# Fetching the rows of each token's earliest expert picks during the last expert steps

## The chip, the cores and the metric

The kernel runs on one core of one Trainium2 chip. The metric is the time of one launch in microseconds. The engines are TensorE (PE, matrix products), VectorE (DVE), ScalarE (ACT), GpSimd (POOL) and SyncE (SP). In this kernel SP computes nothing: it waits on semaphores and issues DMAs, one after the other in program order.

## What is computed

A trunk of two layers over 512 latent tokens and 256 context tokens of width 1024, all in fp32. Each layer mixes tokens (layer 0: gated linear attention beside windowed attention; layer 1: latent attention) and then runs a mixture of experts. Layer 0 sends all 768 tokens (six tiles of 128) through it, layer 1 the 512 latent tokens (four tiles). The part that matters here, cut from the reference:

```
_, idx = lax.top_k(jnp.where(emask, sel, -jnp.inf), TOP_K)      # 8 of 64 experts per token
w = w / jnp.sum(w, axis=-1, keepdims=True) * ROUTED_SCALE
...
hid = jax.nn.silu(xb @ w_g[e]) * (xb @ w_u[e])                  # per expert, hidden size 256
return (hid @ w_d[e]) * wt[:, None]
...
routed = jnp.zeros_like(h).at[buf_tok].add(yb)                  # 8 rows per token, weighted, added
shared = (jax.nn.silu(h @ ws_g) * (h @ ws_u)) @ ws_d            # one shared expert for all tokens
return shared + routed
hl = hl + gt_f * rmsnorm(fl, g_ffn_post[l])
```

## The kernel before, in words

**Routing** (`route`). VectorE picks eight experts per token, sorts the experts by size and writes tables for the other engines into the tile `blocks` (which expert is loaded when, after how many steps a place of the weight ring is free, how many steps there are). Each pick gets a slot: a step and a row in it. `d8` holds each token's eight picks sorted by a code that grows with the step, the latest first.

**Expert steps** (`experts`). A step handles 128 rows: 96 of one expert and 32 of another. GpSimd gathers the rows (L1957), VectorE turns them (L2207), TensorE computes gate and up (L2028) and down (L2044), ScalarE and VectorE read the two halves of the result, and GpSimd scatters 128 result rows to `rows_y` in HBM (L1971), at place token x 8 + pick. Weights of 3 MB per expert go through `ring`, five places of 6144 columns; SP issues their loads in a fixed order. Layer 0 has at least 58 steps, layer 1 at least 52 (`STEADY`); TensorE's loop over steps is unrolled by four and written for up to 128 and 108 steps (`MOST`), so that after the last step TensorE runs through the groups of four that are not needed.

**The combination after the steps.** This is where most of the change lies.
- SP loads the shared expert's down weights into place 0 (L1928) once its last user is done, waits until all results are in HBM (`all_stored`), and fetches for each tile and each pick a block of 128 x 1024 values (512 KB) from `rows_y` into one of twelve buffers `got` (L1938). The order is `seq`: tiles 0 and 1 in turn, picks 0 to 7, then tiles 2 and 3, and in layer 0 tiles 4 and 5. So there are 48 fetches in layer 0 and 32 in layer 1. Fetch j+12 needs the buffer of fetch j: SP waits for `taken` (TensorE is through with it) or `added` (VectorE is).
- TensorE computes the shared down product of two tiles (L2105), then adds three or four weighted picks of each by a product with a diagonal matrix of weights (`choice`, L2114), picks 0, 2 and 5, or 0, 2, 4 and 6 for the last two tiles. Then come the next two tiles, once ScalarE has copied the results out.
- VectorE multiplies and adds the other picks (L2298, L2302), adds TensorE's part (L2309), and after the root of the mean square (ScalarE, L2170 and L2172) finishes the tile (L2281 to L2289).

The twelve buffers lie in ring places 2 to 4, which the last steps still use; the diagonal weights lie in place 1.

Of the kernel before, what the change touches and what calls it, by code (L numbers as in the profile page):

```python
# [15 lines left out]
I32 = mybir.dt.int32  # L16
# [4 lines left out]
P = 128  # L21
# [1348 lines left out]
PAIRS_AT, LAST_AT, LAST_BUT_ONE_AT, STORED_AT, STEADY_AT = (2 * NE + i for i in range(5))  # L1370
# [19 lines left out]
def route(tr, layer, vT, picks, tiles, ring, xg, s_hT, s_sg, gu_landed, down_landed):  # L1390
# [6 lines left out]
    with Phase(nc) as ph:  # L1397
# [33 lines left out]
        cols = ph.sb("cols", [P, 3])  # L1431
        total = ph.sb("total", [REST + 1, 2])
# [19 lines left out]
        rows = ph.ps("rows", [3, P])  # L1452
# [7 lines left out]
        tokens_done, repeated = ph.sem("tokens"), ph.sem("repeated")  # L1460
        cols_set, rows_done, rows_set = ph.sem("cols_set"), ph.sem("rows_done"), ph.sem("rows_set")
# [3 lines left out]
        with ph.block() as block:  # L1465
# [21 lines left out]
            def _(pe):  # L1487
# [93 lines left out]
            def _(dve):  # L1581
# [134 lines left out]
                for at, m, a in ((PAIRS_AT, 1.0, 0.0), (LAST_AT, 2.0, -1.0), (LAST_BUT_ONE_AT, 2.0, -2.0), (STORED_AT, 16.0, -16.0)):  # L1716
                    nc.vector.tensor_scalar(rest_row[:, at:at + 1], total_i[REST:REST + 1, 1:2], m, a, ALU.mult, ALU.add)
                dve.wait_ge(rows_done, 1)
                nc.vector.tensor_copy(tr.blocks[0:3, 0:P], rows[:]).then_inc(rows_set, 1)
# [34 lines left out]
                link(nc.vector.tensor_copy(at_row[:], row_i[:]))  # L1754

# [15 lines left out]

                dve.wait_ge(repeated, 1)
# [4 lines left out]
def experts(tr, layer, cat, ring, xg, picks, tiles, s_hT, s_sg, gu_landed, down_landed):  # L1777
# [15 lines left out]
    seq = [(n + i, k) for n in range(0, n_t, 2) for k in range(TOPK) for i in range(2)]  # L1793
# [4 lines left out]
    by_pe = [j for j, (n, k) in enumerate(seq) if k in for_pe[n]]  # L1798
# [3 lines left out]
    with Phase(nc) as ph:  # L1802
# [24 lines left out]
        room = ring[:, 2:5, :].rearrange("p s n -> p (s n)").rearrange("p (i n) -> p i n", n=D)  # L1827
        got = [room[:, i, :] for i in range(BUFS)]
        fs, sq, h_sq = [room[:, BUFS + i, :] for i in range(2)], room[:, BUFS + 2, :], room[:, BUFS + 3, :]
        post = room[:, BUFS + 4:BUFS + 6, :]  # L1830
# [5 lines left out]
        weigh = ring[:, 1, 0:len(weighed_at) * P].rearrange("p (x m) -> p x m", m=P)  # L1836
# [8 lines left out]
        def table(eng, at, low, high):  # L1845
            return eng.value_load(tr.blocks[REST:REST + 1, at:at + 1], min_val=low, max_val=high)
# [20 lines left out]
        with ph.block() as block:  # L1867
            @block.sync
            def _(sp):
# [60 lines left out]
                y = tr.rows_y.rearrange("(t p k) n -> t p k n", p=P, k=TOPK)  # L1930
# [72 lines left out]
            def _(pe):  # L2003
# [87 lines left out]
                wd = ring[:, 0, 0:2 * D].rearrange("p (k n) -> p k n", k=2)  # L2091
# [872 lines left out]
```

## Time and profile before

| | us |
|---|---|
| median of 3 runs (2602.4 to 2618.84) | 2609.04 |
| the profiled execution | 2585.11 |
| its span in the profile | 2583.1 |

| engine | busy us | share of the span |
|---|---|---|
| PE | 2308.9 | 89% |
| DVE | 1081.3 | 42% |
| POOL | 722.2 | 28% |
| ACT | 440.8 | 17% |

The expert steps of layer 0 run from about 703 to 1347 us, its combination to about 1433 us; those of layer 1 from about 1909 to 2517 us, its combination to the end of the span. The DMA engines moved 634.92 MB, 246 GB/s in the mean. A busy PE is no measure of PE at its peak. The profiled execution is 23.9 us shorter than the median of the runs.

### The profile page before, as it was taken

Reading aid. Unit: us, or ns where it says so; the run is one execution under the profiler, and the core shown is the slowest. Engines: PE = TensorE matmul, PEld = TensorE weight load, DVE = VectorE, ACT = ScalarE, POOL = GpSimd, SP = SyncE. Lnnn points to the kernel's source line nnn. Section 1 sums busy time; section 2 is a strip of 40 time slices with the busy share of each in tenths; the row PEclk is TensorE's granted clock in tenths of the full one; section 3 lists DMA queues with packets and bytes.
Section 4 is the critical chain, followed back from the end, with each engine's and each line's share of the span. In section 5 each row is a group of like instructions: output and inputs, shape, how many; then the busy total and the mean of one; then the engine's idle time right before and its main releaser. Section 6 shows DMA issues by size and latency. Waiting matters only on the chain. (4 is left out here: it accounts for less than half of the span.)

```text
span 2583.1 us, 42313 instructions
## 1 busy us (share of the span) xinstructions
PE 2308.9 (89%) x14794; PEld 962.7 (37%) x14795; DVE 1081.3 (42%) x2295; ACT 440.8 (17%) x994; POOL 722.2 (28%) x869
## 2 busy tenths in 40 slices
PE   6989887696899999999988799899589999999986
PEld 3554344543532333333323444554233232223222
DVE  3999375633642333333326412332453232332325
ACT  2221254321000000000011311331100000000012
POOL 0111102111244554545430000000135454454420
PEclk8999788898999999999999899999899999999998
DMA  8667001201589999999959310011169999999967
GB/s 302 213 211 261 20 1 49 72 33 64 194 334 405 386 413 412 408 391 381 382 226 391 107 42 0 1 66 41 64 259 365 412 409 380 410 398 386 360 277 303
DMA packets 152357, 634.92 MB, mean 246 GB/s; under 512 B 41628, under 2 KB 48392, under 8 KB 101952
## 3 DMA queue, kind: packets, MB, share of 16 engines
q1 hardware_dynamic: 97984, 496.11, 48.6%
q0 software_dynamic: 48656, 127.52, 13.6%
q10 hardware_dynamic: 5616, 10.04, 1.1%
q8 instruction: 52, 0.85, 0.1%
q14 instruction: 49, 0.40, 0.0%
HBM read 600.50 MB, written 65.13 MB: 258 GB/s over the span
## 5 line engine op out<-in xcount | busy, mean ns | idle before, releaser
L2028 PE MATMUL p_gu<-ring,p_xT 128*32 128x512 f32 (+1 forms) x7040 | 792.9, 603 | 32.2 <-DMA ring<-in_w_exp_up 24.5
L1957 POOL DMA_INDIRECT xg<-rows_x,p_idx x448 | 456.1, 1018 | 200.7 <-issue 106.8
L2028 PEld LDWEIGHTS p_gu<-ring,p_xT 128*32 128x32 f32 x7040 | 220.6, 111 | 520.2 <-issue 509.0
L2044 PE MATMUL p_y<-ring,p_hT 128*32 x3520 | 397.8, 592 | 2.4 <-DVE p_hT L2217 2.4
L2213 DVE TENSOR_TENSOR p_sg<-p_gu,p_sg 128x256 f32<-128x256 f32 x110 | 46.7, 425 | 556.6 <-ACT p_sg L2129 556.6
L2207 DVE STREAM_TRANSPOSE p_xT<-xg 128x1024 f32<-128x1024 f32 x112 | 231.7, 2069 | 13.1 <-DMA xg<-rows_x,p_idx 13.1
L2044 PEld LDWEIGHTS p_y<-ring,p_hT 128*32 128x32 f32 x3520 | 114.3, 110 | 264.7 <-issue 264.7
L2223 DVE COPY p_ys<-p_y 128x512 f32<-128x512 f32 x110 | 76.1, 692 | 294.9 <-PE p_y L2044 289.7
L2129 ACT ACTIVATE p_sg<-p_gu 128x256 f32<-128x256 f32 x110 | 42.1, 383 | 822.5 <-PE p_gu L2028 822.5
L1971 POOL DMA_INDIRECT rows_y<-p_ys,p_y_idx x110 | 113.1, 1028 | 97.0 <-POOL p_y_idx L1968 97.0
L2135 ACT COPY p_ys<-p_y 128x512 f32<-128x512 f32 x110 | 64.4, 585 | 342.7 <-PE p_y L2044 342.7
L1363 POOL TENSOR_TENSOR p_row<-p_tmp,p_mod_b 128x1024 f32<-128x1024 f32 x10 | 23.4, 2344 | 337.8 <-DVE p_tmp L1348 337.8
L1968 POOL COPY p_y_idx<-slot_pair 128x1 int32 (+1 forms) x110 | 20.3, 185 | 341.6 <-DVE p_ys L2223 341.6
L514 DVE SCALAR_TENSOR_TENSOR p_part<-decays,silu_c,p_part 128x256 f32<-128x256 f32 x273 | 111.3, 479 | 0.0
L486 PE MATMUL p_bank<-w_in_e,uT_e 128*128 128x512 f32 (+1 forms) x288 | 103.3, 518 | 0.0
L486 PE MATMUL p_bank<-uT_e,w_in_e 128*128 128x384 f32 x288 | 99.9, 503 | 2.3 <-PEq L135 2.3
L1276 PE MATMUL p_yb<-w_out_e,p_cT 128*128 128x512 f32 x192 | 83.8, 595 | 0.0
L514 DVE SCALAR_TENSOR_TENSOR p_part<-cat_e,silu_c,p_part 128x256 f32<-128x256 f32 x175 | 71.9, 479 | 0.0
L2051 PEld LDWEIGHTS p_hb<-ident,p_sg 128*128 128x128 f32 x220 | 34.6, 206 | 98.6 <-issue 90.5
L486 PEld LDWEIGHTS p_bank<-uT_e,w_in_e 128*128 128x128 f32 x288 | 54.8, 195 | 44.2 <-issue 7.9
L486 PEld LDWEIGHTS p_bank<-w_in_e,uT_e 128*128 128x128 f32 x288 | 52.7, 205 | 48.6 <-issue 48.1
L2114 PE MATMUL p_y<-ring 128*128 128x512 f32 x136 | 60.3, 596 | 6.1 <-DMA ring<-rows_y 6.1
(455 smaller groups left out, 2416.3 us busy)
## 6 DMA issues: line engine op xcount, KB each, us to landing
ring<-in_w_exp_gate SPq DMA_DIRECT2D x128, 1024.0 KB, 15.4
ring<-in_w_exp_up SPq DMA_DIRECT2D x128, 1024.0 KB, 20.9
ring<-in_w_exp_down SPq DMA_DIRECT2D x128, 1024.0 KB, 20.2
ring<-rows_y SPq DMA_DIRECT2D x80, 512.0 KB, 10.9
decays<-in_w_mod POOLq DMA_DIRECT2D x24, 1024.0 KB, 6.5
cat_e<-in_w_mod POOLq DMA_DIRECT2D x16, 1024.0 KB, 6.0
p_wmod<-in_w_mod SPq DMA_DIRECT2D x4, 2048.0 KB, 14.0
xg<-rows_x,p_idx POOLq DMA_INDIRECT x448
```

The costliest lines, as they stand in the source:

```text
L486: mm = nc.tensor.matmul(o, lhs, rhs, start=(k == 0), stop=(k == KD - 1))
L514: ins = nc.vector.scalar_tensor_tensor(acc, wm[sl % MBUF][:, k, :], c, acc, ALU.mult, ALU.add)
L1276: mm = nc.tensor.matmul(yb[n % 2][:, half * 512:(half + 1) * 512], cT[n % 2][:, k, :], w[:, k, half * 512:(half + 1) * 512], start=(k == 0 ...
L1957: nc.gpsimd.indirect_dma_start(out=xg[q][:, part * D // QUADS:(part + 1) * D // QUADS], out_offset=None, in_=tr.rows_x[:, :].rearrange("t ...
L1971: nc.gpsimd.indirect_dma_start(out=tr.rows_y[:, :], out_offset=bass.IndirectOffsetOnAxis(ap=y_idx[q][:, 0:1], axis=0), in_=ys[q][:], in_of ...
L2028: mm = nc.tensor.matmul(gu[q][rows, :], xT[q][:, k, rows], (mine if j else other)[:, :, k, :], start=(k == 0), stop=(k == KD - 1))
L2044: mm = nc.tensor.matmul(yb[half][rows, :], hT[q][:, k, rows], (mine if j else other)[:, k, cols], start=(k == 0), stop=(k == 1))
L2114: mm = nc.tensor.matmul(y_of[n % 2][:, half, :], weigh[:, weighed_at[n, k], :], got[j % BUFS][:, half * 512:(half + 1) * 512], start=False ...
L2135: nc.scalar.copy(ys[q][:, 512:D], yb[1]).then_inc(y_a, 1)
L2207: nc.vector.transpose(xT[q][:].rearrange("p k (q b) -> p q k b", q=QUADS), xg[q][:].rearrange("p (q f k) -> p q k f", q=QUADS, k=KD)).then ...
L2213: nc.vector.tensor_tensor(sg[q][:], gu[q][:, DE:2 * DE], sg[q][:], ALU.mult).then_inc(hid_ready, 1)
L2223: nc.vector.tensor_copy(ys[q][:, 0:512], yb[0]).then_inc(y_v, 1)
```

## The change

Fetches go in another order, start earlier and land elsewhere.

- Picks are taken from the other end of the sorted list: pick k of the new program is pick 7 - k of the old, so k = 0 is the token's earliest expert step.
- `seq` now begins with twelve fetches called `ahead`: picks 0 to 3 of tiles 0 and 1, picks 0 and 1 of tiles 2 and 3. The rest follows in the old order.
- The first twelve no longer wait for `all_stored`. They wait until the results of the latest step among them are stored (`early`, computed by new VectorE instructions and one TensorE product in the routing phase) and until their ring places are free (`freed`). `all_stored` is waited for ahead of fetch 13.
- The buffers lie in the order in which ring places fall free in the last steps: first the shared down weights and four buffers, then six, then two with the scratch tiles, then the post-norm weights and the diagonal weights. If there are more steps than `STEADY`, `over` makes SP wait for all of them.
- TensorE's order of work and the split of picks between TensorE and VectorE (by number k) stay as they are.

SyncE's instructions from the last weight loads on, layer 0, before. `p9_taken` and `p9_added` are TensorE and VectorE being through with a buffer; names of semaphores of earlier phases (`p1_...`, `p4_...`) stand for this phase's own where their numbers are used again, here `all_stored` as `p4_sinks`.

```order
L1928 DMA ring<-in_w_sh_down 128x2048 [waits p1_c_loaded,p1_h_loaded4,p1_w_loaded00]
L1938 DMA ring<-rows_y 128x1024 [waits p4_sinks]
L1938 DMA ring<-rows_y 128x1024 x11
L1938 DMA ring<-rows_y 128x1024 [waits p9_taken] x2
L1938 DMA ring<-rows_y 128x1024 [waits p9_added] x2
L1938 DMA ring<-rows_y 128x1024 [waits p9_taken] x2
L1938 DMA ring<-rows_y 128x1024 [waits p9_added] x4
L1938 DMA ring<-rows_y 128x1024 [waits p9_taken] x2
```

The same place in the changed program:

```order
L1951 DMA ring<-in_w_sh_down 128x2048 [waits p1_w_loaded00]
L1965 DMA ring<-rows_y 128x1024 [waits p4_probs_ready,p4_negated]
L1965 DMA ring<-rows_y 128x1024 x3
L1965 DMA ring<-rows_y 128x1024 [waits p1_w_loaded00]
L1965 DMA ring<-rows_y 128x1024 x5
L1965 DMA ring<-rows_y 128x1024 [waits p1_w_loaded00]
L1965 DMA ring<-rows_y 128x1024
L1965 DMA ring<-rows_y 128x1024 [waits p9_taken,p4_sinks]
L1965 DMA ring<-rows_y 128x1024 [waits p9_taken]
L1965 DMA ring<-rows_y 128x1024 [waits p9_added] x2
L1965 DMA ring<-rows_y 128x1024 [waits p9_taken] x2
```

The wait on `all_stored` moved behind twelve fetches, and three waits for ring places stand among them; the fetches behind wait for buffers as before, but the buffers hold other picks.

VectorE in the routing phase, just ahead of the tables' copy into `blocks`, before:

```order
L1713 TENSOR_TENSOR p_total<-p_turn_ends,p_lane_ends 1x1
L1714 TENSOR_SCALAR p_total_i<-p_total 1x1
L1715 TENSOR_SCALAR p_total_i<-p_total_i 1x1
L1717 TENSOR_SCALAR blocks<-p_total_i 1x1 x4
L1719 CAST blocks<-p_rows 3x128
```

and in the changed program:

```order
L1719 TENSOR_TENSOR p_total<-p_turn_ends,p_lane_ends 1x1
L1720 TENSOR_SCALAR p_total_i<-p_total 1x1
L1721 TENSOR_SCALAR p_total_i<-p_total_i 1x1
L1723 TENSOR_SCALAR blocks<-p_total_i 1x1 x4
L1725 TENSOR_SCALAR p_total<-p_total_i 1x1
L1726 TENSOR_TENSOR p_total<-p_total,p_total_i 1x1
L1727 TENSOR_SCALAR blocks<-p_total 1x1
L1729 CAST blocks<-p_rows 3x128
```

Three instructions on one value came in ahead of the copy for which SP's first weight loads wait.

The core of the diff:

```diff
@@ route, TensorE
-                nc.tensor.matmul(rows[:], cols[:], tr.ident[:], start=True, stop=True).then_inc(rows_done, 1)
+                nc.tensor.matmul(rows[:, 0:P], cols[:], tr.ident[:], start=True, stop=True).then_inc(rows_done, 1)
                 at = shared_part(at, here * KD - (n_t - 1) - at)
+
+                pe.wait_ge(latest_set, 1)
+                nc.tensor.matmul(rows[0:1, P:2 * P], latest[:, 4:5], tr.ident[:], start=True, stop=True).then_inc(latest_turned, 1)
@@ route, VectorE
+                link(nc.vector.tensor_scalar(over_at, total_i[REST:REST + 1, 1:2], float(STEADY[layer] // 2), 2.0, ALU.is_gt, ALU.mult))
+                link(nc.vector.tensor_tensor(over_at, over_at, total_i[REST:REST + 1, 1:2], ALU.mult))
+                nc.vector.tensor_scalar(rest_row[:, OVER_AT:OVER_AT + 1], over_at, 1.0, None, ALU.max)
                 dve.wait_ge(rows_done, 1)
...
                 link(nc.vector.tensor_copy(at_row[:], row_i[:]))
+                nc.vector.reduce_max(latest[:, 0:2], at_block[:, 0:2, TOPK - 4:TOPK], AX)
+                link(nc.vector.reduce_max(latest[:, 2:4], at_block[:, 2:4, TOPK - 2:TOPK], AX))
+                nc.vector.reduce_max(latest[:, 4:5], latest[:, 0:4], AX).then_inc(latest_set, 1)
...
                 nc.vector.tensor_copy(token[:], token_i[:]).then_inc(tokens_done, 1)
+                dve.wait_ge(latest_turned, 1)
+                link(nc.vector.reduce_max(newest[:], rows[0:1, P:2 * P], AX))
+                link(nc.vector.tensor_scalar(halves[:, 0:1], newest[:], 2.0, None, ALU.add))
+                link(nc.vector.tensor_scalar(halves[:, 1:2], newest[:], 1.0, 2.0, ALU.add, ALU.max))
+                link(nc.vector.tensor_scalar(halves[:], halves[:], 1, 4, ALU.logical_shift_right, ALU.logical_shift_left))
+                nc.vector.tensor_copy(tr.blocks[0:1, EARLY_AT:EARLY_AT + 2], halves[:])
                 dve.wait_ge(repeated, 1)
@@ experts
-    seq = [(n + i, k) for n in range(0, n_t, 2) for k in range(TOPK) for i in range(2)]
+    ahead = [(n, k) for k in range(4) for n in (0, 1)] + [(n, k) for k in range(2) for n in (2, 3)]
+    seq = ahead + [nk for nk in ((n + i, k) for n in range(0, n_t, 2) for k in range(TOPK) for i in range(2)) if nk not in ahead]
-    by_pe = [j for j, (n, k) in enumerate(seq) if k in for_pe[n]]
+    by_pe = [seq.index((n + i, k)) for n in range(0, n_t, 2) for k in for_pe[n] for i in range(2)]
@@ experts, SyncE
-                sp.wait_ge(y_done, entry(REST, FILLER_END_AT + filler_places[-1], 1, MOST[layer]))
-                for x in range(S2):
-                    fillers = len(range(x, NE - STEADY[layer], S2))
-                    sp.wait_ge(gu_landed[S1 + x], 32 * fillers + 32)
-                    sp.wait_ge(down_landed[S1 + x], 16 * fillers + 16)
-                sp.dma_start(ring[:, 0, 0:2 * D], dr["w_sh_down"][layer].rearrange("(p k) n -> p (k n)", k=2)) \
+                over = entry(REST, OVER_AT, 1, MOST[layer])
+                early = [table(sp, EARLY_AT + q, 16, 8 * MOST[layer], 0) for q in range(2)]
+                freed = [entry(FREED, STEADY[layer] - S1 + i, 1, MOST[layer]) for i in range(3)]
+                sp.wait_ge(y_done, over)
+                sp.wait_ge(y_done, freed[0])
+                sp.dma_start(room[0][:, 0:2, :].rearrange("p i n -> p (i n)"), dr["w_sh_down"][layer].rearrange("(p k) n -> p (k n)", k=2)) \
                     .then_inc(shared_landed, 16)
-                sp.wait_ge(all_stored, 2)
+                for q in range(2):
+                    sp.wait_ge(stored[q], early[q])
                 for j, (n, k) in enumerate(seq):
+                    if j in GOT_FROM[1:]:
+                        sp.wait_ge(y_done, freed[GOT_FROM.index(j)])
+                    if j == BUFS:
+                        sp.wait_ge(all_stored, 2)
                     old = j - BUFS
                     if old in by_pe:
                         sp.wait_ge(taken, by_pe.index(old) + 1)
                     if old in by_dve:
                         sp.wait_ge(added, by_dve.index(old) + 1)
-                    sp.dma_start(got[j % BUFS], y[tiles[n], :, k, :]).then_inc(fetched[j % BUFS], 16)
+                    sp.dma_start(got[j % BUFS], y[tiles[n], :, TOPK - 1 - k, :]).then_inc(fetched[j % BUFS], 16)
```

## Rows read from the trace of the kernel before

**Rows 1.** The chain that ended last, in order of time: start us, us, what.

```profile
2516.61 11.90 issue
2528.51 8.68 PE p_y L2105 x16
2537.19 10.30 PE p_y L2114 x24
2547.49 6.87 PE p_y L2105 x16
...
2556.11 9.98 DMA ring<-rows_y
2566.13 3.71 PE p_y L2114 x8
```

**Rows 2.** Timeline of TensorE, 1340 to 1440: start us, us, engine, line, operation.

```profile
1342.25 3.64 PE L2044 MATMUL p_y<-ring,p_hT 128*32 x32 [1.10 <-DVE p_hT L2217]
1360.17 9.17 PE L2105 MATMUL p_y<-ring,s_hT 128*128 128x512 f32 x16 [14.29 <-issue]
1369.18 10.46 PE L2114 MATMUL p_y<-ring 128*128 128x512 f32 x24
1379.48 7.03 PE L2105 MATMUL p_y<-ring,s_hT 128*128 128x512 f32 x16
```

**Rows 3.** Stretches: us, busy by engine, then PEclk, DMA share, GB/s.

```profile
1371.00:1420.00 49.00, 44.31 (x103) 19.06 (x102) 36.92 (x37) 10.89 (x17) 0.00 (x0) 1.00 1.01 393
2500.00:2521.00 21.00, 15.30 (x136) 4.62 (x132) 5.15 (x7) 5.88 (x18) 3.50 (x6) 1.00 0.08 29
2526.00:2566.00 40.00, 36.19 (x80) 15.68 (x80) 22.95 (x22) 6.08 (x9) 0.00 (x0) 0.93 1.01 390
```

**Rows 4.** Timeline of SyncE's DMA queue, layer 1, in narrow stretches.

```profile
2489.54 0.34 SPq L1928 DMA_DIRECT2D ring<-in_w_sh_down  x1
2521.59 6.12 SPq L1938 DMA_DIRECT2D ring<-rows_y  x12
...
2538.94 3.75 SPq L1938 DMA_DIRECT2D ring<-rows_y  x5
...
2556.11 2.99 SPq L1938 DMA_DIRECT2D ring<-rows_y  x4
```

**Rows 5.** Timeline of SyncE's DMA queue, layer 0.

```profile
1371.09 3.75 SPq L1938 DMA_DIRECT2D ring<-rows_y  x5
...
1388.26 0.32 SPq L1938 DMA_DIRECT2D ring<-rows_y  x1
```

**Rows 6.** Fetches' line: issue to landing, at 1371 alone, then all of layer 1.

```profile
DMA to landing us min/median/max: 3.7/3.7/3.7
...
DMA to landing us min/median/max: 4.0/10.3/15.1
```

**Rows 7.** TensorE's waits, 1371 to 1421, then 2529 to 2571: total us, times, longest.

```profile
PE p_y L2114 <- DMA ring<-rows_y: 4.7, 3, 2.8
...
PE p_y L2114 <- DMA ring<-rows_y: 1.4, 1, 1.4
```

**Rows 8.** VectorE: last additions of layer 0, first product and last additions of layer 1.

```profile
1419.21 5.03 DVE L2302 SCALAR_TENSOR_TENSOR p_xT<-ring,w,p_xT 128x1024 f32<-128x1024 f32 x4
...
2530.62 0.75 DVE L2298 TENSOR_SCALAR p_xT<-ring,w 128x1024 f32<-128x1024 f32 x1 [13.25 <-DMA ring<-rows_y]
...
2566.12 5.06 DVE L2302 SCALAR_TENSOR_TENSOR xg<-ring,w,xg 128x1024 f32<-128x1024 f32 x4
```

**Rows 9.** VectorE in the routing phase of layer 0, timeline.

```profile
653.87 0.14 DVE L1715 TENSOR_SCALAR p_total_i<-p_total_i 1x1 int32<-1x1 int32 x1
654.04 0.32 DVE L1717 TENSOR_SCALAR blocks<-p_total_i 1x1 int32<-1x1 int32 x4
...
685.90 0.75 DVE L1773 TENSOR_SCALAR slot_row<-p_tab,p_quad 128x512 int32<-128x512 f32 x1 [1.25 <-PE p_tab L1549]
```

**Rows 10.** The page, costliest groups: one row of the expert steps.

```profile
L2213 DVE TENSOR_TENSOR p_sg<-p_gu,p_sg 128x256 f32<-128x256 f32 x110 | 46.7, 425 | 556.6 <-ACT p_sg L2129 556.6
```

More of the change, by code:

```diff
@@ L1369 @@
 FILLER_AT, FILLER_END_AT = 0, NE
-PAIRS_AT, LAST_AT, LAST_BUT_ONE_AT, STORED_AT, STEADY_AT = (2 * NE + i for i in range(5))
+PAIRS_AT, LAST_AT, LAST_BUT_ONE_AT, STORED_AT, STEADY_AT, OVER_AT = (2 * NE + i for i in range(6))
+EARLY_AT = P
 def tile_major(cat):
@@ L1431, in route @@
         cols = ph.sb("cols", [P, 3])
+        latest, newest, halves = ph.sb("latest", [P, 5]), ph.sb("newest", [1, 1]), ph.sb("halves", [1, 2], I32)
         total = ph.sb("total", [REST + 1, 2])
@@ L1451, in route @@
         tab = ph.ps("tab", [P, QUADS, MAXBLK])
-        rows = ph.ps("rows", [3, P])
+        rows = ph.ps("rows", [3, 2 * P])
         by_place = ph.ps("by_place", [P, 3, NE])
@@ L1717, in _ @@
                     nc.vector.tensor_scalar(rest_row[:, at:at + 1], total_i[REST:REST + 1, 1:2], m, a, ALU.mult, ALU.add)
+                over_at = total[REST:REST + 1, 1:2]
+                link(nc.vector.tensor_scalar(over_at, total_i[REST:REST + 1, 1:2], float(STEADY[layer] // 2), 2.0, ALU.is_gt, ALU.mult))
+                link(nc.vector.tensor_tensor(over_at, over_at, total_i[REST:REST + 1, 1:2], ALU.mult))
+                nc.vector.tensor_scalar(rest_row[:, OVER_AT:OVER_AT + 1], over_at, 1.0, None, ALU.max)
                 dve.wait_ge(rows_done, 1)
-                nc.vector.tensor_copy(tr.blocks[0:3, 0:P], rows[:]).then_inc(rows_set, 1)
+                nc.vector.tensor_copy(tr.blocks[0:3, 0:P], rows[:, 0:P]).then_inc(rows_set, 1)
                 dve.wait_ge(codes_done, 1)
@@ L1825, in experts @@
         y_copied, y_seen = ph.sem("y_index_copied"), ph.sem("y_seen")
[L1827 to L1830, printed above, removed]
+        freed_first = [homes[(STEADY[layer] + i) % S1] for i in range(S1)]
+        room = [ring[:, x, :].rearrange("p (i n) -> p i n", n=D) for x in freed_first]
+        GOT_FROM = [0, 4, 10]
+        got = [room[0][:, 2 + i, :] for i in range(4)] + [room[1][:, i, :] for i in range(6)] + [room[2][:, i, :] for i in range(2)]
+        fs, sq, h_sq = [room[2][:, 2 + i, :] for i in range(2)], room[2][:, 4, :], room[2][:, 5, :]
+        post = room[3][:, 0:2, :]
         f = [xT[0][:].rearrange("p k n -> p (k n)"), xT[1][:].rearrange("p k n -> p (k n)"), xg[0][:], xg[1][:]]
@@ L1835, in experts @@
         s_gu = [y4[:, 2, :], y4[:, 3, :], y4[:, 1, :]]
-        weigh = ring[:, 1, 0:len(weighed_at) * P].rearrange("p (x m) -> p x m", m=P)
+        weigh = ring[:, freed_first[3], 2 * D:2 * D + len(weighed_at) * P].rearrange("p (x m) -> p x m", m=P)
         post_loaded, fetched = ph.sem("post_loaded"), [ph.sem(f"fetched{i}") for i in range(BUFS)]
@@ L1843, in experts, with table @@
         s_y_placed, shared_added = ph.sem("s_y_placed"), ph.sem("shared_added")
-        def table(eng, at, low, high):
-            return eng.value_load(tr.blocks[REST:REST + 1, at:at + 1], min_val=low, max_val=high)
+        def table(eng, at, low, high, row=REST):
+            return eng.value_load(tr.blocks[row:row + 1, at:at + 1], min_val=low, max_val=high)
         def pair_count(eng):
@@ L2089, in _ @@
                                     down(1, o * UNROLLED + (u + 1), (u + 1) % S1, o * (UNROLLED // S1) + (u + 1) // S1, then)
-                wd = ring[:, 0, 0:2 * D].rearrange("p (k n) -> p k n", k=2)
+                wd = room[0][:, 0:2, :].rearrange("p i n -> p (i n)").rearrange("p (k n) -> p k n", k=2)
                 def shared_down(n):
@@ L2297, in _ @@
                             dve.wait_ge(scaled, n - HELD + 1)
-                        nc.vector.tensor_scalar(ft, got[j % BUFS], tr.w8[:, n, k:k + 1], None, ALU.mult) \
+                        nc.vector.tensor_scalar(ft, got[j % BUFS], tr.w8[:, n, TOPK - 1 - k:TOPK - k], None, ALU.mult) \
                             .then_inc(added, 1)
@@ L2301, in _ @@
                         dve.wait_ge(added, d - 1)
-                        nc.vector.scalar_tensor_tensor(ft, got[j % BUFS], tr.w8[:, n, k:k + 1], ft,
+                        nc.vector.scalar_tensor_tensor(ft, got[j % BUFS], tr.w8[:, n, TOPK - 1 - k:TOPK - k], ft,
                                                        ALU.mult, ALU.add).then_inc(added, 1)
```

5 lines of the change are left out of this document (3 added, 2 removed).

## The prediction

> **What bounds the kernel now.** I read the page first: TensorE is busy for 89% of the span, so a gain must be looked for where TensorE waits. The chain of waits gives the tail of layer 1 [rows 1]: the last down product ends at 2516.6, then come 11.9 us in which TensorE waits for nothing that the profile shows, then shared down products and weighted picks, 9.98 us that are put down to a fetch, and the last picks. Layer 0 has the same picture: the last down product of the steps starts at 1342.25 and lasts 3.64, the next product starts at 1360.17 after 14.29 us of "issue" [rows 2].
>
> This gap is no wait for data: the shared weights were asked for at 2489.54 [rows 4], 39 us before they are used. It goes with the groups of four steps that TensorE's loop has yet to skip. There were 110 steps [rows 10], which is 58 + 52, the least possible; so layer 0 skips 17 groups (15 of 32 used) and layer 1 skips 14 (13 of 27 used), and 14.29 / 17 = 0.84 and 11.90 / 14 = 0.85 us per group. The change leaves these loops alone.
>
> The stretches show the DMA engines nearly idle before the fetches (29 GB/s from 2500 to 2521) and full during them (390 and 393 GB/s) [rows 3]. One fetch of 0.524 MB then takes 0.524 / 0.393 = 1.33 us. That idle time is what the change wants to use. But the issue times of the fetches show how they were paced [rows 4, 5]: twelve at 2521.59, the thirteenth only at 2538.94, in layer 0 at 1371.09, each time when TensorE has finished its first pick (its picks start at 2537.19 and 1369.18, and six take 10.46 us, so 1.74 each). The first twelve need 16 us of the engines, the wait for TensorE's first pick lasts 17.35 us. So the first twelve were hidden behind TensorE's gap and its shared products already.
>
> **The change, part by part.**
>
> *The twelve early fetches.* Do they start early? Taking the reference's routing of its own inputs through the kernel's formulas for slots, the latest step among the early picks is number 46 of layer 0 and 40 of layer 1 (counted from 0), so the wait for stored results is over long before; the ring places are free after 56, 56 and 57 steps, and after 49, 50 and 51. So they start one to three steps before the end, and all have landed before the gap ends. Saved: nothing, since fetch 13 still waits for TensorE's first pick, at the same 1371.1 and 2538.9.
>
> *Picks 4 and 5 of tiles 0 and 1, first new wait.* TensorE takes picks 0, 2 and 5 of these tiles. Before, pick 5 was among the first twelve. Now it is fetch 15 and 16, because four of the twelve buffers hold tiles 2 and 3. Fetch 14 waits for TensorE's second pick, 1.7 us behind fetch 13, and SP issues in order. A fetch into an empty queue lands after 3.7 us in layer 0, 4.0 at the least in layer 1 [rows 6]. Layer 0: fetch 14 issued at 1372.8 lands at 1376.5, fetch 15 at 1377.8; TensorE wants it at 1369.18 + 4 x 1.74 = 1376.1 and is 1.7 us late. Layer 1 the same: 2540.7 + 4.0 + 1.33 = 2546.0 against 2544.1, 1.9 late; I take 1.7 for both.
>
> *The buffers of tiles 2 and 3, second new wait, the one that counts.* Fetch 21 goes into the buffer of fetch 9. Before, that was a pick VectorE had used early. Now it is pick 0 of tile 2, which TensorE reaches only after all picks of tiles 0 and 1 and the shared products of tiles 2 and 3. That moment stands in the trace as the issue of fetch 29, which waited for the same pick: 1388.26 and 2556.11 [rows 4, 5]. With the 1.7 us it becomes 1390.0 and 2557.8. Behind it in SP's queue stand fetch 21 and all others: 28 in layer 0, 12 in layer 1. Meanwhile fetches 13 to 20 are through in 8 x 1.33 = 11 us, so the DMA engines idle for several us, and then everything left is bound by them:
> - Layer 0: fetch 22 (one TensorE pick later) at 1391.7, lands at 1395.4; 26 more x 1.33 give 1430.0 for the last, VectorE's addition of 1.28 gives 1431.3. Before, the last of the four back-to-back additions ended at 1419.21 + 5.03 = 1424.2 [rows 8]. **+7.1 us.**
> - Layer 1: fetch 22 at 2559.5, lands at 2563.5; 10 x 1.33 give 2576.8, plus 1.28 = 2578.1, against 2566.12 + 5.06 = 2571.2 [rows 8]. **+6.9 us.**
> Could VectorE be the later one in layer 0? It is busy 36.92 of the 49 us from 1371 to 1420 [rows 3], and its part of tiles 0 and 1 is done before fetch 23 lands at about 1397; what is left fits into the 33 us to 1430, so it adds nothing.
>
> The Trainium skill, DMA: Bandwidth & Descriptors, section "Anatomy of one DMA", fits 2.0 us plus bytes / 436 GB/s, 3.2 us for such a fetch; the two restarts per layer would cost 2.6 us less in all by it, and the sum below would be 13. The same section says that DMA engines wait on no semaphore, the issuing sequencer does; that speaks against this change, as fetches whose buffers are free queue behind one that is not, and the issue times above agree.
>
> *Routing.* VectorE gets three instructions on one value ahead of the copy of the tables; linked ones of this size follow each other by 0.17 us (653.87, 654.04 [rows 9]): 0.17 x 2 + 0.1 = 0.45. Three maxima over 8, 4 and 4 values per partition have no row; the nearest are these small ones and one over 512 values (0.75 [rows 9]), so between 0.3 and 2.3; I take 0.45, as they are tiny. Five instructions behind the token table fall into VectorE's wait of 1.25 us for TensorE [rows 9] and fit (about 0.9). TensorE's extra product comes where its queue holds shared products as filling. So 0.9 us per layer on the path to the first gather: **+1.8 us**, bounds 1.5 and 5.5.
>
> *Free edits.* The diagonal weights and post-norm weights move to the place freed last; both are written after the last step, as before. The reversed pick order changes no count. SP's six table reads come after the last load, where it waits for a step anyway. Early fetches share the DMA engines with the last scatters; each has a step or more before its buffer is needed. If that cover fails, a scatter landing late would hold a step by a few us.
>
> **Sum.** 7.1 + 6.9 + 1.8 = 15.8 us on the profiled execution's 2585.1, so 2600.9. The median of the runs is 23.9 above that execution; carried over, 2609.0 + 15.8 = **2625 us**. A measurement of this kernel tells about 1%, 26 us, from no change; the forecast lies within.
>
> **The rivals.**
> - *Restarts are dearer* (0.14). After `all_stored` VectorE got fetch 3 at 2530.62 [rows 8], 8 us after its issue at about 2522.6, not 4. Four restarts at 4 us more give +16: 2641. Against it: the 3.7 us were measured at just such a restart.
> - *TensorE's gap shrinks* (0.08), not slower. If skipping groups is slow because its instructions come through DMA engines that are busy with fetches, the gap loses at most the part beside them, 1360.2 - 1352.2 and 2528.5 - 2521.6, 14.9 us, and all that waits for TensorE moves up: net +0.9, 2610. It decides from 7.5 us per layer. Against it: 0.84 and 0.85 us per group with differing overlap. The Trainium skill, Advanced Engine Details and Errata, "Control Flow Timing", gives 51 and 108 ns for branches; were that all that is left, 31 groups would take 5 us instead of 26 and the sum would be -5. No row shows skips that fast.
> - *The pace of fetches no longer matters* (0.10), faster. Were the stream never behind, TensorE would lose its waits of 4.7 and 1.4 us [rows 7]: 15.8 turns into 1.8 - 6.1 = -4.3, 2605. For that fetch 21 would have to be issued some 9 us earlier, ahead of TensorE's first pick of tile 2; the order of the buffers says no. It is also the most that can be gained.
> - *The early start does not happen* (0.05): the table waits hold SP to the last step. Then the twelve go as before and the rest waits as forecast: 2625 again.
>
> Forecast 0.60, other ways 0.03. The range holds the forecast, the gain at its most and the dear restarts: **2605 to 2641**. Faster by over 1% would need 26 us where 6 are there: 0.02. Slower by over 1% takes the dear restarts and more: 0.10. Within: 0.88.
>
> **What would show it.** In the profile of the changed kernel: twelve fetches issued before 1347 and 2516; fetch 13 still at about 1372 and 2540; a pause in SP's issues until TensorE's first pick of tile 2, near 1391 and 2559, with a dip in DMA share before it; TensorE waiting for DMA in L2114's place far more than 6.1 us in all; VectorE's last addition 7 us later against the end of the steps. The forecast is wrong if TensorE's gap is not 14.3 and 11.9 us, or if fetch 21 is issued before the shared products of tiles 2 and 3 end.

## The result, and the profile after

| | before, us | changed, us |
|---|---|---|
| median of 9 runs each | 2603.03 | 2633.87 |
| lowest and highest | 2598.84, 2618.84 | 2628.16, 2645.58 |
| span of the profiled execution | 2583.1 | 2643.8 |

The changed kernel is slower: the ratio of the times is 1.01, with a 95% interval of 1.0078 to 1.0123. The medians lie 30.8 us apart. The two profiled executions lie 60.7 us apart, about twice that, so not all of it is the change: 17.5 us lie in the expert steps of layer 0 and 10.6 us ahead of them. The run of the kernel before once more, below, takes that up; the tails are what can be compared.

By **tail** I mean the stretch from the end of the last down product of the steps to the end of VectorE's last addition of the shared part (line 2309 before, 2336 now). It ended in these rows; before, VectorE's timeline near 1424 and 2571:

```profile
1424.15 2.35 DVE L2309 TENSOR_TENSOR p_xT<-p_xT,cat_e 128x1024 f32<-128x1024 f32 x2
...
2571.10 2.35 DVE L2309 TENSOR_TENSOR xg<-xg,cat_o 128x1024 f32<-128x1024 f32 x2
```

and in the changed kernel:

```profile
1467.39 2.35 DVE L2336 TENSOR_TENSOR p_xT<-p_xT,cat_e 128x1024 f32<-128x1024 f32 x2
...
2631.78 2.35 DVE L2336 TENSOR_TENSOR xg<-xg,cat_o 128x1024 f32<-128x1024 f32 x2
```

Layer 0: 1426.50 - 1345.89 = 80.6 before, 1469.74 - 1373.97 = 95.8 now. Layer 1: 2573.45 - 2516.61 = 56.8 before, 2634.13 - 2561.70 = 72.4 now. Together 15.16 + 15.59 = 30.75 us, as much as the distance of the medians. Where it arises stands in TensorE's timeline of the changed kernel, first layer 0, which answers to [rows 2]:

```profile
1391.17 9.12 PE L2132 MATMUL p_y<-ring,s_hT 128*128 128x512 f32 x16 [17.19 <-issue]
1400.12 7.03 PE L2141 MATMUL p_y<-ring 128*128 128x512 f32 x16
1412.09 5.40 PE L2141 MATMUL p_y<-ring 128*128 128x512 f32 x8 [4.93 <-DMA ring<-rows_y]
```

and layer 1, which answers to [rows 1]:

```profile
2573.85 9.98 PE L2132 MATMUL p_y<-ring,s_hT 128*128 128x512 f32 x16 [12.16 <-issue]
2583.68 7.03 PE L2141 MATMUL p_y<-ring 128*128 128x512 f32 x16
2594.78 6.34 PE L2141 MATMUL p_y<-ring 128*128 128x512 f32 x8 [4.07 <-DMA ring<-rows_y]
...
2607.82 3.60 PE L2141 MATMUL p_y<-ring 128*128 128x512 f32 x8
2613.45 3.49 PE L2141 MATMUL p_y<-ring 128*128 128x512 f32 x4 [2.04 <-DMA ring<-rows_y]
```

The 24 picks that ran in one piece (10.46 us) are broken after 16: TensorE waits 4.93 and 4.07 us for pick 5 of tile 0, and the eight products behind the wait take 5.40 and 6.34 us where eight take 3.60 elsewhere. SyncE's queue shows the pause that the forecast spoke of. Layer 1, then layer 0, in narrow stretches, answering to [rows 4, 5] (a count is that of the stretch asked for, so there are further fetches behind some of the rows):

```profile
2537.01 2.23 SPq L1965 DMA_DIRECT2D ring<-rows_y  x4
2545.49 0.80 SPq L1965 DMA_DIRECT2D ring<-rows_y  x2
2556.37 0.80 SPq L1965 DMA_DIRECT2D ring<-rows_y  x2
2585.63 2.46 SPq L1965 DMA_DIRECT2D ring<-rows_y  x3
2609.73 2.51 SPq L1965 DMA_DIRECT2D ring<-rows_y  x3
...
1402.08 1.99 SPq L1965 DMA_DIRECT2D ring<-rows_y  x2
1426.10 2.04 SPq L1965 DMA_DIRECT2D ring<-rows_y  x2
```

The early fetches start before the steps end (2561.7) as forecast, fetch 13 at TensorE's first pick (2585.63), fetch 21 at TensorE's first pick of tile 2 (2609.73, 1426.10). The stretches from the end of the gap to fetch 21, and behind it, against the full engines of [rows 3] (columns as there):

```profile
1391.17:1426.10 34.93, 30.00 (x61) 12.95 (x62) 9.89 (x8) 6.09 (x9) 0.00 (x0) 0.89 0.34 121
2573.85:2609.73 35.88, 31.81 (x61) 13.65 (x62) 9.90 (x8) 6.09 (x9) 0.00 (x0) 0.82 0.33 117
2609.73:2631.87 22.14, 14.56 (x28) 4.90 (x27) 12.61 (x13) 2.02 (x2) 0.00 (x0) 0.92 0.89 330
```

Here the same stretches of the kernel before:

```profile
1360.17:1388.26 28.09, 28.09 (x61) 12.48 (x62) 15.49 (x14) 6.09 (x9) 0.00 (x0) 0.93 0.99 383
2528.51:2556.11 27.60, 27.60 (x61) 12.31 (x62) 15.50 (x14) 6.08 (x9) 0.00 (x0) 0.94 1.00 389
```

The same 61 products take 6.8 and 8.3 us longer, with the DMA engines busy for a third of the time (0.34 and 0.33). TensorE's waits for fetches answer to [rows 7]; layer 0, then layer 1:

```profile
PE p_y L2141 <- DMA ring<-rows_y: 13.0, 5, 4.9
...
PE p_y L2141 <- DMA ring<-rows_y: 9.8, 5, 4.1
```

That is 22.8 us against 6.1.

### The profile page after: what moved, and what is told of

Its sections match the earlier page's. It is cut to its first block and busy times, and to the rows that moved or that the text cites. A ratio compares the mean times of both kernels' runs of the same rounds, so it can differ in the third digit from the quotient of the medians.

```text
span 2643.8 us, 42377 instructions
## 1 busy us (share of the span) xinstructions
PE 2335.9 (88%) x14798; PEld 975.5 (37%) x14799; DVE 1083.5 (41%) x2317; ACT 440.9 (17%) x994; POOL 724.0 (27%) x869
## 5 line engine op out<-in xcount | busy, mean ns | idle before, releaser
L1363 POOL TENSOR_TENSOR p_row<-p_tmp,p_mod_b 128x1024 f32<-128x1024 f32 x10 | 23.5, 2346 | 337.5 <-DVE p_tmp L1348 337.5
L2141 PE MATMUL p_y<-ring 128*128 128x512 f32 x136 | 69.4, 661 | 22.9 <-DMA ring<-rows_y 22.9
L486 PEld LDWEIGHTS p_bank<-uT_e,w_in_e 128*128 128x128 f32 x288 | 54.9, 195 | 44.4 <-issue 8.2
```

Source lines behind the costliest of these rows:

```text
L486: mm = nc.tensor.matmul(o, lhs, rhs, start=(k == 0), stop=(k == KD - 1))
L2141: mm = nc.tensor.matmul(y_of[n % 2][:, half, :], weigh[:, weighed_at[n, k], :], got[j % BUFS][:, half * 512:(half + 1) * 512], start=False ...
```

## The experiments

They were run in three groups, each on one chip with its own runs of the kernel before; ratios hold within a group. The table gives what the runs showed, and from each profile the gap and the tail of each layer, worked out as above.

| kernel | median us | ratio to before (95%) | gap L0, L1 | tail L0, L1 | both tails |
|---|---|---|---|---|---|
| before, shown above | | | 14.3, 11.9 | 80.6, 56.8 | 137.5 |
| before again | 2602.2, one run | | 14.0, 12.0 | 81.2, 57.5 | 138.8 |
| changed, shown above | 2633.9 | 1.010 (1.0078 to 1.0123) | 17.2, 12.2 | 95.8, 72.4 | 168.2 |
| changed again | 2631.2 | 1.0117 (1.0090 to 1.0143) | 17.0, 12.1 | 94.3, 72.0 | 166.2 |
| old order | 2607.1 | 1.0011 (0.9991 to 1.0030) | 17.2, 12.2 | 83.7, 59.0 | 142.7 |
| TensorE takes pick 3 | 2619.4 | 1.0062 (1.0045 to 1.0079) | 17.4, 12.2 | 89.7, 64.7 | 154.4 |
| VectorE's picks held | 2617.2 | 1.0056 (1.0028 to 1.0084) | 17.2, 12.2 | 83.9, 61.4 | 145.3 |
| late start | 2620.5 | 1.0092 (1.0074 to 1.0110) | 14.5, 12.0 | 94.1, 69.9 | 164.0 |
| before, skip in chunks | 2593.5 | 0.9988 (0.9971 to 1.0005) | 7.7, 4.4 | 78.1, 54.9 | 132.9 |
| old order, skip in chunks | 2587.1 | 0.9964 (0.9948 to 0.9979) | 9.7, 4.7 | 77.4, 51.6 | 128.9 |
| changed, 18 buffers | 2609.4 | 1.0016 (0.9997 to 1.0035) | 17.3, 12.2 | 82.5, 58.0 | 140.5 |
| old order, 18 buffers | 2601.7 | 0.9983 (0.9963 to 1.0003) | 17.1, 12.3 | 76.9, 55.5 | 132.4 |
| old order, chunks, 18 buffers | 2584.5 | 0.9928 (0.9904 to 0.9952) | 9.8, 4.7 | 69.4, 48.1 | 117.4 |

The first group ("changed again" down to "VectorE's picks held") had the kernel before at 2604.6; the second ("before again", late start and the two with 12 buffers and chunks) at 2596.7; the third (18 buffers) at 2605.6. Gaps and tails are of one profile each, the medians of four to ten runs. One of the ten runs of the old order with 18 buffers took 8460.6 us; its ratio leaves it out, and the cause of it is open.

### The changed kernel again

> The changed kernel once more, as the control that the next three are held against on the same chip. From its first profile: against the kernel before, each layer's tail (from the end of the last step's down product to the end of VectorE's last weighted addition) is 15.2 and 15.6 us longer (93.5 for 78.3, 70.2 for 54.6). If the tails are all of it, the total is +31 over before and a second profile shows the same two tails whatever the expert steps take. If instead the steps grew because of the change (they took 17 us more in layer 0 in that profile), the steps of this profile are again that much longer.

Measured: +26.6 us of medians, tails within 2 us of the first profile. The effect repeats.

### Old order of the fetches, early start kept

```diff
-    ahead = [(n, k) for k in range(4) for n in (0, 1)] + [(n, k) for k in range(2) for n in (2, 3)]
+    ahead = [(n, k) for k in range(6) for n in (0, 1)]
...
```

The maxima over the latest steps are taken over the picks of the new list, here and in the later kernels with another list.

> The early start is kept, but the first twelve fetches are the old ones, picks 0 to 5 of tiles 0 and 1, so no buffer holds a row of tiles 2 and 3. Theory 1 (held buffers cost both stalls): tails back to about 78 and 54 us, no pause in SP's issues longer than before, total 29 to 31 us below the changed kernel, within 3 us of the kernel before, since the early start gains nothing behind TensorE's gap. Rival (the cost is the early traffic, or the new routing instructions, that lengthen the steps): it stays 20 us or more above before.

Measured: 24.1 us below the changed kernel, less than the 29 to 31 expected, and not to be told from the kernel before. TensorE, layer 1:

```profile
2561.97 9.65 PE L2132 MATMUL p_y<-ring,s_hT 128*128 128x512 f32 x16 [12.19 <-issue]
2571.46 10.46 PE L2141 MATMUL p_y<-ring 128*128 128x512 f32 x24
```

The picks are whole again. So the loss lies in which picks the twelve buffers hold, and both tails together say the same as the medians (-23.6 against -24.1, both against the changed kernel run again).

### The first wait alone taken away

TensorE takes pick 3 of tiles 0 and 1, which is among the early twelve, in place of pick 5.

```diff
-    for_pe = [(0, 2, 5) if n < n_t - 2 else (0, 2, 4, 6) for n in range(n_t)]
+    for_pe = [(0, 2, 3) if n < 2 else (0, 2, 5) if n < n_t - 2 else (0, 2, 4, 6) for n in range(n_t)]
```

> Fetch order as changed, but TensorE takes picks 0, 2 and 3 of tiles 0 and 1 instead of 0, 2 and 5, so all its picks of these tiles are among the early twelve; the buffers held for tiles 2 and 3 stay. Theory 1: only the first stall goes. TensorE reaches its first pick of tile 2 at 27.6 to 28.1 us after its gap instead of 34.9 to 35.9, fetch 21 is issued that much earlier, tails near 86.5 and 62 us, total about 15 us below the changed kernel. Rival (the held buffers are all of it and TensorE's third pick matters as little as the 1.7 us that I forecast): only 3 to 4 us below.

Measured: 11.9 us below the changed kernel, where 15 were expected; tails -4.6 and -7.2. TensorE, layer 1:

```profile
2565.34 10.46 PE L2141 MATMUL p_y<-ring 128*128 128x512 f32 x24
...
2582.51 3.60 PE L2141 MATMUL p_y<-ring 128*128 128x512 f32 x8
2587.99 5.56 PE L2141 MATMUL p_y<-ring 128*128 128x512 f32 x8 [1.88 <-DMA ring<-rows_y]
```

The first wait is gone and the second stays. Against the old order this kernel has the second wait alone: after the gap it needs 72.3 and 52.6 us against 66.5 and 46.8, so the second wait is worth 5.8 us in each layer.

### The second wait alone taken away

The last four of the twelve early places go to picks of VectorE: pick 4 of tiles 0 and 1, pick 1 of tiles 2 and 3. Fetches 13 and 14 are pick 6, so that pick 5, TensorE's, stays fetch 15 and 16.

```diff
-    ahead = [(n, k) for k in range(4) for n in (0, 1)] + [(n, k) for k in range(2) for n in (2, 3)]
+    ahead = [(n, k) for k in range(5) for n in (0, 1)] + [(2, 1), (3, 1), (0, 6), (1, 6)]
```

> The buffers held for tiles 2 and 3 are only two, with their pick 1, which VectorE takes early; pick 5 of tiles 0 and 1 stays fetch 15 and 16. Theory 1: only the second pause goes, the first stall of TensorE stays: fetch 21 is issued without waiting for TensorE's first pick of tile 2, that pick still comes at about 35 us after the gap, and the tails are near 86 and 62 us, total 12 to 16 us below the changed kernel. Rival (second pause is what counts, as forecast, 10 us for both layers, the rest lies elsewhere): same number for it but e2 then shows 3 to 4 us, and the two together do not reach the 30 of e1.

Measured: 14.0 us below the changed kernel. TensorE, layer 1:

```profile
2565.64 7.03 PE L2141 MATMUL p_y<-ring 128*128 128x512 f32 x16
2576.17 6.39 PE L2141 MATMUL p_y<-ring 128*128 128x512 f32 x8 [3.50 <-DMA ring<-rows_y]
...
2589.27 13.90 PE L2141 MATMUL p_y<-ring 128*128 128x512 f32 x32
```

The first wait stands (3.50, and 4.12 in layer 0), the later ones are gone. By the tails it costs little by itself: after the gap this kernel needs 66.7 and 49.3 us, 0.2 and 2.5 more than the old order. The queue goes on fetching while TensorE waits, and the old order has a wait of its own later on in layer 0, which is not there in this kernel. The old order, layer 0:

```profile
1429.50 5.40 PE L2141 MATMUL p_y<-ring 128*128 128x512 f32 x8 [3.54 <-DMA ring<-rows_y]
```

On top of the second wait, the first is worth 5.0 to 6.3 us in layer 0 and 7.2 to 7.7 in layer 1 (after the gap, changed kernel in both profiles, against the kernel in which TensorE takes pick 3): it delays the very pick that fetch 21 waits for. **By the tails, then, the two waits don't add up**: 2.7 and 11.6 us alone, 23.5 together. The medians don't bear this out: they put the first wait alone at 10.0 us and the second alone at 12.2, which nearly makes the 24.1 of both. The six runs behind the first spread from 2613.1 to 2631.9. What the first wait costs alone is open, between 2.7 and 10 us.

### The kernel before, once more

> The kernel before once more, for a second profile of it. In all four profiles with the change in it layer 0's steps took 676 to 678 us (from the slot table to the last down product) and TensorE's gap behind them 17.0 to 17.4 us; in the first profile of the kernel before 660.0 and 14.3. If that is how an execution happens to go, a second profile shows values like 676 and 17 in some execution of this kernel too, and its span is near 2603. If the change costs the steps something, it shows 660 and 14.3 again, and a span near 2585.

Measured: its gaps and tails are those of the first profile within 0.7 us. Its steps of layer 0 took 670.1 us, though, from the copy of the slot table to the last down product, where the first profile has 660.0. So this stretch differs between profiles of the same program by 10 us. It goes with the chip more than with the kernel: the four profiles taken on this chip (the kernel before, with and without chunks, the late start, and the old order started early with chunks) have 669.1 to 670.1, the seven on the other two chips, all of programs made from the changed one, 674.5 to 678.4; the changed kernel's first has 677.5. On this one chip, then, neither the new instructions nor the early fetches lengthen the steps. What sets the length is open.

### Late start

All twelve fetches wait for `all_stored` again; order and buffers as in the change.

```diff
-                    if j == BUFS:
+                    if j == 0:
                         sp.wait_ge(all_stored, 2)
```

> The changed kernel with its wait for all stored results put ahead of the first fetch again, so nothing is fetched early; order, buffers and the rest as changed. Theory 1 (the early twelve were hidden behind TensorE's gap anyway): within 3 us of the changed kernel (31 above before), tails again near 92 and 70 us, fetch 13 issued at the same distance from the gap's end. Rival (the early start does gain, and the loss is larger than it seems): 10 us or more above the changed kernel. Other rival (early traffic beside the last steps costs time): below the changed kernel, with layer 0's steps back near 660 us.

Measured: 1.0092, inside the intervals of the changed kernel. The early start gives the changed kernel nothing. TensorE's gap in layer 0 is shorter here, 14.49 us against 17.19, but the part behind it is as much longer (79.6 us against 77.3 and 78.6), so that the tail is nearly the same (94.1 against 94.3 and 95.8).

```profile
1370.56 9.05 PE L2132 MATMUL p_y<-ring,s_hT 128*128 128x512 f32 x16 [14.49 <-issue]
```

### The gap cut, with the old and the early start

The loop over the groups of four steps is put into chunks of four groups, with one test each, so that TensorE skips up to 17 groups in a few tests.

```diff
-                with pe.Fori(STEADY[layer] // UNROLLED, -(-MOST[layer] // UNROLLED)) as o:
-                    with pe.If(o * (UNROLLED // 2) < pairs):
+                CHUNK = 4
+                begin, end = STEADY[layer] // UNROLLED, -(-MOST[layer] // UNROLLED)
+                with pe.Fori(0, -(-(end - begin) // CHUNK)) as c:
+                    with pe.If((c * CHUNK + begin) * (UNROLLED // 2) < pairs):
+                        with pe.Fori(0, CHUNK) as r:
+                            o = c * CHUNK + r + begin
+                            with pe.If(o * (UNROLLED // 2) < pairs):
...
```

On the kernel before:

> The kernel before, with TensorE's loop over groups of four steps beyond the fixed ones put into chunks of four groups that are skipped at once. Theory (the gap is 0.85 us per skipped group): layer 0 skips 3 groups and 4 chunks, 6 us instead of 14 to 17; layer 1 skips 4 chunks, 3.4 instead of 11.9. Then the fetches, which start only when all is stored, become what TensorE waits for: the first lands 8 us later, so of 17 us less gap some 4 to 8 us come back as total. Rival (gap is something else, such as one slow load of code): gaps unchanged, total unchanged.

On the old order with early start:

> Early start with the old pick order (as in e1_old_order_early) and the same chunked skip. Theory (the early start is worth nothing only because TensorE's gap covers the first twelve fetches): with the gap cut it pays. Tails near 70 and 46 us, total 12 to 17 us below e1_old_order_early and 6 us or more below e6_before_chunked_skip. Rival (early fetches are worth nothing whatever the gap): the same total as e6_before_chunked_skip within 3 us.

Measured: the gap falls to 7.7 and 4.4 us on the kernel before, so it is the skipping. Layer 1 skips four chunks, so one costs 4.35 / 4 = 1.09 us, hardly more than the 0.85 of a single group: by this estimate the price is that of a skip, not of what is skipped. The time hardly moves (0.9988; 4 to 8 us were expected), because TensorE now runs into fetches that the gap had hidden: the part behind the gap grows from 66.3 and 44.9 us to 70.3 and 50.5. Its timeline, layer 1, of the kernel before with chunks:

```profile
2526.96 8.51 PE L2110 MATMUL p_y<-ring,s_hT 128*128 128x512 f32 x16 [4.35 <-issue]
...
2539.08 3.70 PE L2119 MATMUL p_y<-ring 128*128 128x512 f32 x8 [0.18 <-DMA ring<-rows_y]
2546.74 5.40 PE L2119 MATMUL p_y<-ring 128*128 128x512 f32 x8 [3.96 <-DMA ring<-rows_y]
```

and with the early start:

```profile
2529.35 10.01 PE L2137 MATMUL p_y<-ring,s_hT 128*128 128x512 f32 x16 [4.74 <-issue]
2539.19 10.46 PE L2146 MATMUL p_y<-ring 128*128 128x512 f32 x24
```

Here the early start pays: 6.4 us by the medians, 0.9964 against 0.9988, though the two intervals still touch, and 4.0 us by both tails. The tails expected (near 70 and 46 us) were missed: they are 77.4 and 51.6.

### More buffers

Six further buffers in ring place 0, which is free by then, so that a fetch waits for a pick 18 places ahead and not 12.

```diff
-    BUFS, HELD = 12, 4
+    BUFS, EARLY, HELD = 18, 12, 4
...
+            + [ring[:, 0, :].rearrange("p (i n) -> p i n", n=D)[:, i, :] for i in range(6)]
...
-                    if j == BUFS:
+                    if j == EARLY:
```

On the changed kernel:

> The changed kernel with six more buffers, in ring place 0, which neither kernel uses after the last filler expert (18 instead of 12; fetches 13 to 18 start once all is stored). The order of fetches and of TensorE's work stays as changed. Theory 1 (what costs is that a fetch needs a buffer held until TensorE's first pick of tile 2): fetch 21 then follows fetch 3, which VectorE is through with, both stalls go, tails at or a little below those of the kernel before, total 0 to 8 us below before and some 30 below the changed kernel. Rival (the order of fetches in itself, with tiles 2 and 3 ahead of picks 4 to 7, is what costs): half or more of the 30 us stay.

On the old order with early start:

> Early start in the old order with 18 buffers. Fetch 19 is the first that waits for TensorE, so the stream is ahead of TensorE and VectorE. Theory: TensorE's waits for fetches (4.7 and 1.4 us in the kernel before) go, total 4 to 8 us below e1_old_order_early, 2 to 6 below before. Rival (VectorE or TensorE is the bound already): within 2 us of before.

And on that with chunks as well:

> Everything that helped at once: early start in the old order, chunked skip, 18 buffers. Theory: the gap of e7 (9.7 and 4.7 us) and behind it TensorE without waits for fetches: 59 to 62 and 41 to 43 us from the gap's end to the last addition (65.4 and 44.6 in e7), total 4 to 8 us below e7_early_chunked_skip, 14 to 18 below before. Rival (something else is late next, VectorE or the post-norm chain): no more than 2 us below e7.

Measured: the changed order with 18 buffers is back at the kernel before (1.0016). Both waits behind the gap are gone. TensorE in it, layer 1, then one of its waits in layer 0:

```profile
2558.22 10.46 PE L2142 MATMUL p_y<-ring 128*128 128x512 f32 x24
...
2575.38 10.46 PE L2142 MATMUL p_y<-ring 128*128 128x512 f32 x24
2586.75 3.70 PE L2142 MATMUL p_y<-ring 128*128 128x512 f32 x8 [0.91 <-DMA ring<-rows_y]
...
1415.98 1.98 PE L2142 MATMUL p_y<-ring 128*128 128x512 f32 x4 [1.65 <-DMA ring<-rows_y]
```

Most of the harm that the changed order does thus comes from its meeting twelve buffers, but not all: with 18 buffers it still lies 7.7 us above the old order by the medians and 8.1 by the tails, and TensorE waits for fetches for 4.0 us in layer 0 and 0.9 in layer 1, where the old order with 18 buffers has no such wait in either.

With the old order the part after the gap falls below that of the kernel before (59.8 and 43.2 us against 66.3 and 44.9), the time by 0.17%, not to be told from nothing. **All three together beat both kernels**: 0.9928, 0.9904 to 0.9952, 21 us below the kernel before by the medians, 19 by the ratio. The chunks are worth 17.2 us of it on the same chip (2584.5 against 2601.7 with 18 buffers and no chunks). What the early start adds here was not run: there is no kernel with chunks and 18 buffers that starts late. Neither layer has a wait for a fetch left; layer 1:

```profile
2531.72 10.15 PE L2138 MATMUL p_y<-ring,s_hT 128*128 128x512 f32 x16 [4.67 <-issue]
2541.71 10.46 PE L2147 MATMUL p_y<-ring 128*128 128x512 f32 x24
...
2558.87 13.90 PE L2147 MATMUL p_y<-ring 128*128 128x512 f32 x32
```

## Why the prediction was right, and where it was off

**The time.** Forecast 2625, range 2605 to 2641; measured 2633.9. The sum was 15.8 us; the medians show 30.8, the ratio 20 to 32. The direction and the mechanism held, the size was half. That the time still fell into the range is partly luck: the forecast was built on the median of three runs, which was 6 us above that of nine. On the latter the same sum gives 2619 and a range up to 2635, with 2633.9 just inside. "Within 1%" had 0.88, and the measurement sits on that border. The tails are made up as follows: layer 0, 2.9 us of gap, 6.8 to fetch 21 and 5.4 behind it; layer 1, 0.2, 8.3 and 7.1. The forecast had 0, 1.7 and 5.4, and 0, 1.7 and 5.2.

**The early start saves nothing.** Right: fetch 13 goes at TensorE's first pick, and the late start costs the changed kernel nothing. The kernels with chunks show that the gap was the cover.

**The second new wait, "the one that counts".** Right in place and size: forecast 7.1 and 6.9 us with the first wait's 1.7 in it, so 5.4 and 5.2 alone; measured alone, in the kernel in which TensorE takes pick 3, 5.8 and 5.8.

**The first new wait is the term that was mis-sized.** It stood with 1.7 us a layer. From the end of the gap to fetch 21 there are 6.8 and 8.3 us more. They are made of three things, read in the rows above:
- The wait itself: 4.93 and 4.07 us, not 1.7 and 1.9. I let a fetch into the empty queue land after 3.7 to 4.0 us and each one behind it 1.33 later. The first one did land so. The changed kernel's VectorE, layer 1, where fetches 13 and 14 land:

```profile
2589.41 1.28 DVE L2329 SCALAR_TENSOR_TENSOR p_xT<-ring,w,p_xT 128x1024 f32<-128x1024 f32 x1 [21.92 <-DMA ring<-rows_y]
2593.51 1.28 DVE L2329 SCALAR_TENSOR_TENSOR p_xT<-ring,w,p_xT 128x1024 f32<-128x1024 f32 x1 [2.81 <-DMA ring<-rows_y]
```

  Issued at 2585.63, fetch 13 is there after 3.8 us. Fetch 14 went out at TensorE's second pick, 2587.30 in the chain of waits, and took 6.2; fetch 15 is in the same chain:

```profile
2587.30 0.32 SPq L1965
...
2587.67 7.06 DMA ring<-rows_y
```

  So fetch 15 is there 7.06 us after its own issue and 7.4 after that of fetch 14, where I had put 5.3 from the latter. Fetches 13 to 16 were issued within 2.5 us (2585.63 to 2588.1), so they ran beside each other; how much of the 6.2 and 7.1 us that makes no row tells. The Trainium skill, DMA: Bandwidth & Descriptors, section "Anatomy of one DMA", has a fit for DMAs that GpSimd issues; an estimate by it is 3.2 us for each of these, which SyncE issues, and no restart here was that fast.
- The clock: behind the wait the granted clock starts at the lower of its two levels. Five us right behind it in layer 1:

```profile
2595.00:2600.00 5.00, 5.00 (x6) 1.96 (x7) 2.68 (x3) 1.01 (x1) 0.00 (x0) 0.50 0.86 343
```

  A share of 0.50 is 1.2 GHz. In layer 0 the share over the eight products is 0.68, so the clock came back within them. The kernel before has 1.00 over its picks of the same tiles (2537.19 to 2547.50). Eight products take 5.40 and 6.34 us for 3.60, so 1.8 and 2.7 more. The forecast had no term for this.
- In layer 1 the shared products behind the gap took 9.98 against 8.68 us. They start at the lower clock in every kernel and differ from profile to profile (9.81 in the kernel before, profiled again); this 1.3 is not the change's.

Layer 0: 4.93 + 1.8 = 6.7 of 6.8; layer 1: 4.07 + 2.7 + 1.3 = 8.1 of 8.3. So the step that failed is the size of this term: the fetches behind the first of a restart took longer than the forecast let them, and it had nothing for the clock.

**Behind fetch 21** layer 0 needed 41.37 us to the last weighted addition where it was 35.98, so +5.4, as forecast; layer 1 22.14 for 15.07, so +7.1 where 5.2 was forecast. The restart is again what is longer: fetch 22, issued at 2611.45, let TensorE go on at 2617.45, 6.0 us later, not 4.0.

**The gap of layer 0** was to stay at 14.3 and became 17.2. A gap other than 14.3 and 11.9 was one of the two signs that the forecast itself named for being wrong, and in layer 0 it was wrong there. It is 17.0 to 17.4 in the seven profiles with an early start and unchunked skip, 14.0 to 14.5 in the three without. In layer 1 it rose by 0.1 to 0.4. The stretches of the two gaps in the changed kernel, and of the late start's in layer 0:

```profile
1373.97:1391.17 17.20, 0.01 (x2) 0.03 (x1) 6.09 (x7) 6.43 (x21) 2.84 (x4) 0.62 0.72 284
2561.70:2573.85 12.15, 0.00 (x0) 0.03 (x1) 5.73 (x7) 4.68 (x15) 2.92 (x3) 0.68 0.16 58
```

```profile
1356.07:1370.56 14.49, 0.00 (x2) 0.03 (x1) 0.69 (x1) 6.43 (x21) 2.32 (x4) 0.66 0.54 193
```

In layer 0 the early fetches, issued as late as 1369, still run in the gap; in layer 1 they went out earlier and are through. The late start has fetches in the gap as well (193 GB/s), but only its later part. VectorE's work in the gap is no rival: it rose as much in layer 1 (5.73 us) as in layer 0 (6.09), and there the gap hardly moved. This fits traffic that slows the skipping, the reverse of the rival by which the gap shrinks, but it is not shown to be that. Nor is it shown that the early start alone lengthens the gap so far: the late start's profile and those with 17 us are from different chips. On one chip there is only the pair with chunks, 7.7 us on the kernel before and 9.7 with the early start.

**Routing** was put at 0.9 us a layer. From the totals to the slot table the changed program takes 0.3 to 0.5 us more in layer 0 and 0.7 in layer 1, so about 1.1 together, under the bound of 1.5: the three small instructions follow each other by 0.16 to 0.19 us, and the maxima over a few values take 0.15 to 0.16 each.

**The rivals.** "Restarts are dearer" named 2641 and +31.8, nearest to the 30.8 measured, but for another reason: the first fetch of a restart took its 3.7 to 3.8 us, the ones right behind it 6 to 7, and the clock did the rest. "The pace of fetches no longer matters" came true only in the old order with 18 buffers. "The early start does not happen" is refuted by SyncE's rows.

## What to carry to other kernels

In a queue that issues in order, a buffer must go to whatever is used first, not to what is ready first: before giving a prefetched piece a buffer, ask which later transfer will wait for that buffer and what stands behind it. Price a new wait with its restart (several pieces, not one) and with TensorE's clock after it, and ask whether two waits lie in one chain, as here, where the first, on top of the second, cost 5 to 8 us in each layer. An early start is worth nothing while something else covers the transfers: take the cover away first, here the skipping, then start early and add buffers.

## What the runs showed of the hardware

- Skipping a group of four unrolled steps on TensorE costs 0.84 to 0.85 us, though nothing in it runs; one test over four groups brought 14.0 down to 7.7 us and 12.0 to 4.4, which is 1.09 us for a skipped chunk. The Trainium skill, Advanced Engine Details and Errata, "Control Flow Timing", gives 51 and 108 ns for branches; a skipped group here costs several times that, and what the rest is no row shows.
- The same skipping takes 2 to 3 us longer in layer 0 in the profiles in which fetches run beside its start (14.5 against 17.2, on different chips; with chunks 7.7 against 9.7, on one chip). That the fetches cause it is not shown.
- A queue that had run dry gave its first 0.524 MB after 3.8 us and the next two, issued 1.7 and 2.0 us behind it, after 6.2 and 7.1 from their own issue, with the DMA engines far from full at first:

```profile
2585.00:2590.00 5.00, 5.00 (x13) 2.25 (x12) 0.59 (x1) 0.00 (x0) 0.00 (x0) 1.00 0.51 141
```

- After a wait of 4.07 us TensorE went on at 1.2 GHz for most of the eight products behind it (a share of 0.50 from 2595 to 2600), after one of 4.93 us for part of them (0.68 over the eight). After a wait of 2.04 us in layer 1 four products took 3.49, but after one of 1.85 us in layer 0 only 1.98, at a share of 1.00.
